# A depthwise convolution's four channel tiles dealt out anew between VectorE and GpSimd, with VectorE's running sum in SBUF instead of PSUM

### Which function is being tuned?

```python
proj = xn @ w_in[l]
q, k, v, ca, cg = jnp.split(proj, ...)            # 3 x 512 for attention, 2 x 512 for the convolution
...                                               # rmsnorm of q and k, attention over 8 heads -> y_attn
a = ca * jax.nn.sigmoid(cg)                       # (256, 512): four tiles of 128 channels
a = causal_dwconv(a, conv_dw_w[l], conv_dw_b[l])  # 31 taps, each channel by itself
a = jax.nn.silu(group_norm(a, conv_norm_g[l], conv_norm_b[l], 8))
y_mix = jnp.concatenate([y_attn, a], axis=-1) @ w_out[l]
x = x + g1 * y_mix
...                                               # gated MLP with a width-3 convolution
```

### What does the change do?

Tiles 0 and 2 go to ScalarE and GpSimd, and tiles 1 and 3 to VectorE. The products of tile 0 are made first, then those of tile 2; GpSimd adds each product by itself, 256 elements in 60 instructions, with eight slots of one product each. ScalarE makes six products in a loop step instead of ten. VectorE starts with 20 taps of tile 1 alone instead of 10 of tile 2, does seven taps in steps 2 and 3, ten in steps 4 to 7 and none in step 8, and keeps its running sum in `conv` in SBUF. Each group-norm pair waits for one tile of VectorE and one of GpSimd.

```diff
@@ -67,14 +67,13 @@
 
 
 
-LEAD = 10
-TAPS = [(2, i) for i in range(LEAD)]
-TAPS += [(t, i - LEAD * (t == 3)) for i in range(LEAD, CONV_TAPS) for t in (2, 3)]
+LEAD = 20
+TAPS = [(1, i) for i in range(LEAD)]
+TAPS += [(t, i - LEAD * (t == 3)) for i in range(LEAD, CONV_TAPS) for t in (1, 3)]
 TAPS += [(3, i) for i in range(CONV_TAPS - LEAD, CONV_TAPS)]
-MULTS = [(t, i) for i in range(CONV_TAPS) for t in (0, 1)]
-MULTS_PER_STEP = 10
-PROD_SLOTS = KT // 2
-CONV_BANK = 3
+PAIR_TAPS = (TAPS.index((1, CONV_TAPS - 1)) + 1, len(TAPS))
+MULTS = [(t, i) for t in (0, 2) for i in range(CONV_TAPS)]
+MULTS_PER_STEP = 6
 
 
 def bucket_ranges():
@@ -216,17 +215,9 @@
         def parts(m):
             return w_hi[:, m % PARTS, :], w_lo[:, m % PARTS, :]
 
-        def tap_prod(i, j):
-
-            return xmod[:, 2 * (i % PROD_SLOTS) + j, :]
-
-        def tap_prods(i):
-
-            return xmod[:, 2 * (i % PROD_SLOTS):2 * (i % PROD_SLOTS) + 2, :]
-
-        def conv_sum(j):
-
-            return bank[CONV_BANK][:, (j - 2) * SEQ:(j - 1) * SEQ]
+        def tap_prod(n):
+
+            return xmod[:, n % KT, :]
 
         POOL_LOWS = 5
 
@@ -317,16 +308,20 @@
                 nc.gpsimd.tensor_tensor(act_lo[:, k, :], xmod[:, k, :], act_hi[:, k, :].bitcast(f32),
                                         ALU.subtract).then_inc(xn_lo_pool, 1)
 
-            for i in range(1, CONV_TAPS):
-                pool.wait_ge(tap_mult, 2 * i + 2)
+            added = 0
+            for n, (j, i) in enumerate(MULTS):
+                if i == 0:
+                    continue
+                pool.wait_ge(tap_mult, n + 1)
                 if i >= 2:
-                    pool.wait_ge(pool_tap, i - 1)
-                nc.gpsimd.tensor_tensor(conv[:, 0:2, :], conv[:, 0:2, :], tap_prods(i), ALU.add).then_inc(pool_tap, 1)
+                    pool.wait_ge(pool_tap, added)
+                nc.gpsimd.tensor_tensor(conv[:, j, :], conv[:, j, :], tap_prod(n), ALU.add).then_inc(pool_tap, 1)
+                added += 1
 
             for g in range(2):
                 pool.wait_ge(gn_centred, g + 1)
-                if g == 0:
-                    pool.wait_ge(pool_tap, CONV_TAPS - 1)
+                if g == 1:
+                    pool.wait_ge(pool_tap, len(MULTS) - 2)
                 nc.gpsimd.tensor_tensor(xmod[:, 2 * g:2 * g + 2, :], conv[:, 2 * g:2 * g + 2, :],
                                         conv[:, 2 * g:2 * g + 2, :], ALU.mult).then_inc(gn_sq, 1)
 
@@ -438,9 +433,9 @@
                         nc.scalar.activation(conv[:, j, :], glu[:, j, 0:SEQ], ACT.Identity, scale=w,
                                              bias=col("conv_b", j)).then_inc(tap_mult, 1)
                     else:
-                        if i > PROD_SLOTS:
-                            act.wait_ge(pool_tap, i - PROD_SLOTS)
-                        nc.scalar.activation(tap_prod(i, j), glu[:, j, i:i + SEQ], ACT.Copy, scale=w).then_inc(tap_mult, 1)
+                        if n >= KT:
+                            act.wait_ge(pool_tap, sum(k > 0 for _, k in MULTS[:n - KT + 1]))
+                        nc.scalar.activation(tap_prod(n), glu[:, j, i:i + SEQ], ACT.Copy, scale=w).then_inc(tap_mult, 1)
                     done_mults[0] = n + 1
 
             for m in range(SP_AT["v", 1] + 1):
@@ -657,12 +652,11 @@
                     w = col("conv_w", j * CONV_TAPS + i)
                     if i == 0:
                         dve.wait_ge(glu_ready, j + 1)
-                        nc.vector.tensor_scalar(conv_sum(j), glu[:, j, 0:SEQ], w, col("conv_b", j), ALU.mult,
+                        nc.vector.tensor_scalar(conv[:, j, :], glu[:, j, 0:SEQ], w, col("conv_b", j), ALU.mult,
                                                 ALU.add).then_inc(tap, 1)
                     else:
                         dve.wait_ge(tap, TAPS.index((j, i - 1)) + 1)
-                        to = conv_sum(j) if i < CONV_TAPS - 1 else conv[:, j, :]
-                        nc.vector.scalar_tensor_tensor(to, glu[:, j, i:i + SEQ], w, conv_sum(j),
+                        nc.vector.scalar_tensor_tensor(conv[:, j, :], glu[:, j, i:i + SEQ], w, conv[:, j, :],
                                                        ALU.mult, ALU.add).then_inc(tap, 1)
                     done_taps[0] = n_tap + 1
 
@@ -681,16 +675,14 @@
                     after(m - 1)
                 if 1 <= m <= SP_AT["v", 1] - 2:
                     split_lo(m + 2)
-                if 2 <= m:
-                    taps(10)
+                if 2 <= m < SP_AT["v", 0]:
+                    taps(7 if m < SP_AT["qk", 0] else 10)
 
             def gn_centre(g):
 
                 dve.wait_ge(gn_mean, g + 1)
-                if g == 0:
-                    dve.wait_ge(pool_tap, CONV_TAPS - 1)
-                else:
-                    dve.wait_ge(tap, len(TAPS))
+                dve.wait_ge(tap, PAIR_TAPS[g])
+                dve.wait_ge(pool_tap, (g + 1) * (CONV_TAPS - 1))
                 both = conv[:, 2 * g:2 * g + 2, :].rearrange("p a b -> p (a b)")
                 nc.vector.tensor_tensor(both, both, bank[GN_BANK[g]][:, :], ALU.subtract).then_inc(gn_centred, 1)
 
@@ -1066,10 +1058,8 @@
 
             def gn_means(g):
 
-                if g == 0:
-                    pe.wait_ge(pool_tap, CONV_TAPS - 1)
-                else:
-                    pe.wait_ge(tap, len(TAPS))
+                pe.wait_ge(tap, PAIR_TAPS[g])
+                pe.wait_ge(pool_tap, (g + 1) * (CONV_TAPS - 1))
                 for c in range(2):
                     last = nc.tensor.matmul(bank[GN_BANK[g]][:, c * SEQ:(c + 1) * SEQ], half_mean[:, :],
                                             conv[:, 2 * g + c, :], start=True, stop=True)
```

### Where does the old version spend its time?

One profiled execution on the slowest core, in us unless ns is written; L12 is line 12 of the kernel. 1 busy time (PEld: TensorE's weight loads), 2 busy tenths in 40 slices (PEclk: granted clock), 3 DMA queues, 4 the chain that ended last, 5 costly groups with the idle time before them and its releaser, 6 DMA issues.

```text
span 380.8 us, 6139 instructions
## 1 busy us (share of the span) xinstructions
PE 354.9 (93%) x2408; PEld 300.4 (79%) x2408; DVE 245.6 (64%) x424; ACT 202.4 (53%) x313; POOL 73.6 (19%) x97
## 2 busy tenths in 40 slices
PE   1999898898689989999899999999999999999995
PEld 1677786877546538777699898999989898999984
DVE  0383546766853756764797766767685766767665
ACT  3542777777701563945847545546455535536430
POOL 7421059999900200001300000000000000000000
PEclk9999999899899996999999999999999999999999
DMA  8999958577957395353056455456446456410003
GB/s 313 427 419 420 398 199 312 214 289 264 376 196 311 136 388 250 113 219 111 2 217 218 142 199 206 150 199 219 169 165 222 132 201 218 144 81 2 2 0 111
DMA packets 12653, 79.50 MB, mean 209 GB/s; under 512 B 1353, under 2 KB 2769, under 8 KB 3281
## 3 DMA queue, kind: packets, MB, share of 16 engines
q1 hardware_dynamic: 12416, 78.97, 54.7%
q10 hardware_dynamic: 144, 0.13, 0.1%
q0 software_dynamic: 64, 0.01, 0.0%
HBM read 78.05 MB, written 1.06 MB: 208 GB/s over the span
## 4 chain that ended last, share of the span: by engine, by line
PE 70%; POOL 10%; DVE 9%; ACT 4%; issue 3%; DMA 3%; SPq 0%; POOLq 0%; DVEq 0%; ACTq 0%
PE bank L900 20%; PE bank L901 19%; PE bank L902 19%; POOL conv L324 10%; DMA raw<-in_stream 3%; PE bank L920 2%; DVE w_lo L587 2%; DVE bank L665 2%; ACT w_hi L357 2%; PE bank L1144 2%; PE bank L1164 1%; PE bank L1154 1%; PE bank L954 1%; PE bank L1063 1%; ACT xmod L443 1%
## 5 line engine op out<-in xcount | busy, mean ns | idle before, releaser
L587 DVE TENSOR_TENSOR w_lo<-raw,w_hi 128x2048 fp32r<-128x2048 f32 x47 | 108.2, 2303 | 60.5 <-ACT w_hi L357 60.4
L900 PE MATMUL bank<-act_hi,w_hi 128*128 128x256 f32 x480 | 138.5, 289 | 5.3 <-DVE glu L674 3.4
L901 PE MATMUL bank<-act_lo,w_hi 128*128 128x256 f32 x480 | 136.4, 284 | 0.0
L902 PE MATMUL bank<-act_hi,w_lo 128*128 128x256 f32 x480 | 136.2, 284 | 0.0
L900 PEld LDWEIGHTS bank<-act_hi,w_hi 128*128 128x128 f32 x480 | 92.6, 193 | 11.9 <-issue 7.3
L357 ACT ACTIVATE w_hi<-raw 128x2048 fp32r<-128x2048 f32 x47 | 89.6, 1906 | 7.0 <-DMA raw<-in_stream 5.9
L901 PEld LDWEIGHTS bank<-act_lo,w_hi 128*128 128x128 f32 x480 | 92.7, 193 | 0.4
L902 PEld LDWEIGHTS bank<-act_hi,w_lo 128*128 128x128 f32 x480 | 92.6, 193 | 0.0
L324 POOL TENSOR_TENSOR conv<-conv,xmod 128x512 f32<-128x512 f32 x30 | 49.5, 1651 | 22.1 <-ACT xmod L443 18.1
L547 ACT ACTIVATE bias<-bank,cols 128x256 f32<-128x256 f32 x44 | 22.3, 557 | 35.7 <-PE bank L902 35.7
L345 POOL TENSOR_TENSOR xmod<-xr,qk 128x256 f32<-128x256 f32 x1 | 0.7, 723 | 186.4 <-DVE qk L889 186.4
(11 more groups left out here) (158 smaller groups left out, 390.8 us busy)
## 6 DMA issues: line engine op xcount, KB each, us to landing
raw<-in_stream SPq DMA_DIRECT2D x71, 1024.0 KB, 5.5
xt<-in_x_t SPq DMA_DIRECT2D x1, 1024.0 KB, 4.9
bias<-toeplitz_rows SPq DMA_DIRECT2D x1, 1024.0 KB, 9.8
xr<-in_x_rows SPq DMA_DIRECT2D x1, 1024.0 KB, 9.1
out<-xmod SPq DMA_DIRECT2D x3, 256.0 KB, 2.0
gates_b<-in_ada_b_gates SPq DMA_DIRECT2D x1, 256.0 KB, 8.5
cols<-in_cols SPq DMA_DIRECT2D x1, 185.0 KB, 2.5
out<-xmod SPq DMA_DIRECT2D x1, 128.0 KB, 1.8
```

Of the source, the lines that this page charges most:

```text
L587: nc.vector.tensor_tensor(w_lo[:, m % PARTS, :], slot(*SPLIT[m]), w_hi[:, m % PARTS, :].bitcast(f32), ALU.subtract).then_inc(lo_done, 1)
L900: nc.tensor.matmul(o, sh, mh, start=first, stop=False)
L901: nc.tensor.matmul(o, sh, ml, start=False, stop=False)
L902: return nc.tensor.matmul(o, sl, mh, start=False, stop=last)
```

### What were the times without the change?

| | |
|---|---|
| median of 3 runs | 382.57 us (381.81 to 382.99) |
| profiled execution | 382.57 us, its span 380.8 us |
| mean granted TensorE clock | 0.982 |
| PE busy | 354.9 us, 93% of the span |
| DVE busy | 245.6 us, 64% |
| ACT busy | 202.4 us, 53% |
| POOL busy | 73.6 us, 19% |
| chain that ended last, by engine | PE 70%, POOL 10%, DVE 9%, ACT 4% |
| the same, line L324 (GpSimd's tap add) | 10% |
| 44 to 125 us: ACT xmod L443 waiting for POOL conv L324 | 10.8 us, 10 times |

### What was expected?

The prediction took GpSimd's sum of convolution taps to pace the kernel where the change acts. About 7 us up to the last split, 2.4 us to the reciprocal and about 2 us behind it gave +11 us: 393.5 us, range 385 to 402.

### Faster or slower?

New time over old: 1.012, so slower.

The changed kernel takes 387.87 us (386.4 to 388.31), against 382.36 us for the kernel before: a ratio of 1.012, 95% interval 1.0076 to 1.0167. It is slower, as forecast, but by 5.5 us (1.2%) and not by 11.

What follows compares the result with a forecast made beforehand.

Steps and rivals of the forecast that it cites:

- The main cause of the slowdown: VectorE's taps, with their sum in SBUF: each reads two SBUF operands, so taps and GpSimd's adds were expected to exclude each other.
- the cost of the five loop steps up to the last split: Loop steps with weight splits: 10.6 us each against 9.06 us, so about 7 us more at the last split.
- The price of a tap: VectorE's taps behind the last split: each waits for an add of 0.72 us, 1.12 us per tap.
- The ten taps behind the last split: From last split to reciprocal: 13.5 us with ten taps against 11.1 us with twenty before, 2.4 us more.
- The two microseconds behind the reciprocal: Behind the reciprocal: eight taps left, four ahead of the copy that the next matmuls need, about 2 us more.
- The prediction's case for the other side: Whole loop: taps do not hold up GpSimd, the step falls to TensorE's pace, about 375 us; chance of faster 0.11.

### Why the prediction had the right sign and twice the size

**The main cause of the slowdown was forecast, and it is shown.** With the running sum in SBUF, VectorE's tap has two SBUF operands and waits for GpSimd's adds. With the sum put back into PSUM and all else as changed, the kernel took 370.8 us instead of 387.87; with the sum moved to SBUF in the kernel before and nothing else, it took 398.66 us instead of 382.0. The sum's place costs about 17 us either way. In the changed kernel's trace ten taps take 4.04 us with GpSimd idle and 8.3 to 8.5 us beside its adds. Writing SBUF is not by itself what makes such a tap wait: in the kernel before, the last tap of a tile takes its sum from PSUM and writes SBUF, and beside adds of 512 elements it took 0.47 us. The timeline of the kernel before, 101 to 103 us, shows it (start us, us, what, count):

```profile
99.83 4.10 POOL L324 TENSOR_TENSOR conv<-conv,xmod 128x512 f32<-128x512 f32 x3
102.40 0.47 DVE L665 SCALAR_TENSOR_TENSOR conv<-glu,cols,bank 128x256 f32<-128x256 f32 x1
```

The Trainium skill, page "SBUF — State Buffer", section "Who interferes with whom", says that "A DVE instruction with two SBUF inputs contends with a GpSimd instruction that reads SBUF". The trace agrees (0.40 against 0.86 us a tap). The same page of the Trainium skill, section "SBUF: two separate sides", says that whichever of the two starts first holds the shared ports for its whole instruction while the other blocks. The trace does not agree in the size: a tap and an add together take 0.86 us, and 0.40 us and 0.73 us one after the other would be 1.13; there the measurement decides.

**The step that failed is the cost of the five loop steps up to the last split.** The prediction charged each of them 10.6 us (six adds, ten taps and a split in turn) instead of 9.06, and so put the last split 7 us later. It came 1.5 us later. The five steps took 8.73, 8.87, 10.57, 6.70 and 10.63 us (starts of VectorE's splits at 54.02, 62.75, 71.62, 82.19, 88.89 and 99.52 us). Two came to 10.6 us, but by luck: they are made of a split of 2.3 to 2.5 us and ten taps of 0.83 to 0.86 us, each on the period of an add. Two had only seven taps, which the sum overlooked. In one the taps ran at full speed, since GpSimd had run out of products: ScalarE had stood idle 5.1 us for TensorE and 4.3 us for a weight transfer. Together the five took 45.5 us against 42.6 before. The first of them began 1.4 us earlier, with the later landing of the first transfers (1.76 us in the profiled execution) taken off. With six products per step and nothing else changed in the kernel before, that split began 0.8 us earlier; the rest fits ScalarE's idle time of 2.43 us for tile 1 before, ahead of its products, which products of tile 0 alone do not need, but it was not tested apart. So 45.5 less 42.6 less 1.4 gives 1.5 us at the last split instead of 7.

**The price of a tap was too high as well.** The prediction made a tap beside an add 0.40 + 0.72 = 1.12 us. Measured, it takes 0.86 us, which is just the add's own period of 0.87 us: the taps do not slow the adds at all.

**The ten taps behind the last split** were to cost 2.4 us more than the twenty of before. They cost 0.65 us less: 10.45 us from split to reciprocal (99.52 to 109.97) against 11.11 us, because a tap takes 0.86 and not 1.12 us.

**The two microseconds behind the reciprocal came by another way, so their size was right by luck.** The prediction had TensorE wait for a copy that stands behind four of the remaining taps. From the reciprocal to the matmuls that spread the norms it did take 2.6 us more (6.67 against 4.05 us), but the copy was done by 113.87 us and those matmuls began at 116.64. TensorE was held by 24 matmuls ahead of them, which took 5.2 us at a granted clock of 0.53 instead of 2.9 us at 1.00, after an idle time of 6.3 us. Filling that idle time did not win the cost back: with transposes in it the kernel took 387.47 us, and in the execution profiled the clock was 0.65 at 145 to 157 us instead of 1.00. The three stretches (1.5 us up to the last split, 0.65 us less up to the reciprocal, 2.6 us behind it) add up to the 3.5 us by which the profiled execution ends later, its later start taken off.

**What the sum did not set apart is the gain inside the change.** It put the new step of 10.6 us against the old 9.06 us without saying how much of the old step the smaller number of products takes away. In the kernel before, with six products per step instead of ten and nothing else changed, the time was 372.7 us, 10.0 us less. In the changed kernel with its sum in PSUM, putting the number back to ten took the time from 370.8 to 387.08 us. The old step was ScalarE's wait for GpSimd: five adds of 512 elements and the hold-up beside a split made its 9.06 us, and the weight split stood behind them on ScalarE. The prediction's case for the other side had this right: it gave 375 us for taps that do not hold up GpSimd, with a loop at TensorE's pace, and the changed kernel with its sum in PSUM took 370.8 us. So the result is the difference of two effects, about 17 us lost to the sum's place and 11 us gained from the rest, most of it (10 us by itself) from the number of products.

### What carries over to other kernels?

Before one engine's accumulator moves between PSUM and SBUF, look at what GpSimd does in the same stretch: here an instruction that took 0.40 us took on the period of the add beside it, 0.86 us by adds of 256 elements and 1.39 us by adds of 512. When a change holds a new wait and a new share of work, price each against the kernel before by itself, and step by step, since the two may be far larger than their difference (17 and 11 us here, 5.5 us net). Where a split of the weights stands in an in-order queue behind work that another engine must first consume, the amount of that work per step can set the pace of the whole loop: here six products instead of ten gave 10 us.

### What was not expected of the hardware?

- A tap and an add do not exclude each other for their whole recorded length. An add of 256 elements shows 0.73 us and a tap alone 0.40 us, yet a pair takes 0.86 us, and GpSimd keeps its pace of one add in 0.87 us. It has that pace with no tap beside it too: in the changed kernel with its sum in PSUM it made 15 adds in 12.98 us behind VectorE's last tap. Only VectorE pays. Beside adds of 512 (1.28 us) the taps follow each other every 1.41 us, not every 1.68.
- The first tap of a tile has a single SBUF input and still waits when it writes SBUF. In the timeline of the kernel before with its sum in SBUF it takes 1.38 us, while the product with the gate, which has one input in PSUM, takes 0.41 us amid the same adds. Into PSUM, in the kernel before, the first tap took 0.54 us. Why it waits is not shown.

```profile
62.80 1.38 DVE L660 TENSOR_SCALAR conv<-glu,cols 128x256 f32<-128x256 f32 x1
64.22 12.79 DVE L665 SCALAR_TENSOR_TENSOR conv<-glu,cols,conv 128x256 f32<-128x256 f32 x9
76.93 0.41 DVE L674 TENSOR_TENSOR glu<-bank,glu_gate 128x256 f32<-128x256 f32 x1
```

- With TensorE's idle time ahead of one stretch filled, the heads behind it had the full clock (1.00, against 0.81 at 127.5 to 145.1 us) and a later stretch did not (0.65 against 1.00), in the one execution profiled of each kernel; the time was unchanged.
